# Weight remainders of an output projection: every fourth one moved from GpSimd to VectorE, with one semaphore per buffer place

**Profiler page.** The page is one execution under the profiler, slowest core; times in us unless marked ns, Lnnn a source line. Parts: engine busy times, 40 slices in busy tenths (PEclk is TensorE's granted clock), DMA queues, the critical chain, the costliest instruction groups (busy, mean ns, idle before and its releaser), DMA issues.

```text
span 3334.7 us, 29424 instructions
## 1 busy us (share of the span) xinstructions
PE 2560.5 (77%) x8831; PEld 1472.1 (44%) x8831; DVE 1816.5 (54%) x2776; ACT 596.6 (18%) x1125; POOL 1461.6 (44%) x1230
## 2 busy tenths in 40 slices
PE   8999867777777776767699998676777777777775
PEld 8987623333333332333399776232333333333332
DVE  6151655555555555555477315555555555555555
ACT  4433201000001000000154432010000010000001
POOL 7875443333333333333288553433333443333332
PEclk9999988888888888888899898888888888888888
DMA  7644999999999999999965349999999999999998
GB/s 236 183 160 138 351 397 422 422 422 422 422 422 422 421 420 417 404 414 413 357 205 177 125 141 359 394 422 421 421 406 410 415 422 420 414 422 422 420 422 336
DMA packets 249486, 1203.49 MB, mean 361 GB/s; under 512 B 24389, under 2 KB 108725, under 8 KB 117686
## 3 DMA queue, kind: packets, MB, share of 16 engines
q0 software_dynamic: 147456, 1073.81, 77.8%
q1 hardware_dynamic: 101942, 128.66, 12.1%
HBM read 1200.29 MB, written 2.10 MB: 361 GB/s over the span
## 4 chain that ended last, share of the span: by engine, by line
DMA 57%; PE 26%; issue 9%; DVE 5%; ACT 1%; POOL 0%; POOLq 0%; DVEq 0%; ACTq 0%; SPq 0%
DMA proj<-in_peer_u,experts 54%; PE ps L698 7%; PE ps L486 5%; PE ps L488 5%; PE ps L487 5%; DMA raw<-in_peer_w_q 2%; DVE proj L1272 2%; PE ps L640 2%; DMA vring<-in_peer_v,experts 1%; PE ps L480 1%; DVE proj L1072 1%; PE ps L648 0%; DVE proj L1069 0%; POOL vring L428 0%; PE ps L601 0%
## 5 line engine op out<-in xcount | busy, mean ns | idle before, releaser
L698 PE MATMUL ps<-vring,scratch 128*128 128x512 f32 x3968 | 1789.3, 612 | 696.8 <-ACT scratch L915 658.9
L698 PEld LDWEIGHTS ps<-vring,scratch 128*128 128x128 f32 x3968 | 773.7, 197 | 1712.4 <-issue 1665.7
L1272 DVE CUSTOM_DVE_ANT_0 proj<-proj,ps 128x2048 f32<-128x2048 f32 x448 | 1024.9, 2288 | 901.3 <-DMA proj<-in_peer_u,experts 875.5
L412 POOL DMA_INDIRECT proj<-in_peer_u,experts x512 | 490.9, 959 | 1227.6 <-DVE dots L1272 964.6
L428 POOL DMA_INDIRECT vring<-in_peer_v,experts x512 | 496.9, 971 | 461.7 <-PE ps L698 292.3
L391 POOL TENSOR_TENSOR w_low<-raw,w_high 128x1024 fp32r<-128x1024 f32 x192 | 469.5, 2448 | 159.5 <-ACT w_high L749 158.9
L749 ACT ACTIVATE w_high<-raw 128x1024 fp32r<-128x1024 f32 x192 | 203.9, 1064 | 313.4 <-PE ps L488 313.1
L486 PE MATMUL ps<-zT_high,w_high 128*128 128x256 f32 x896 | 255.7, 285 | 0.0
L487 PE MATMUL ps<-zT_low,w_high 128*128 128x256 f32 x896 | 254.3, 284 | 0.0
L488 PE MATMUL ps<-zT_high,w_low 128*128 128x256 f32 x896 | 254.3, 284 | 0.0
L1272 DVE CUSTOM_DVE_ANT_0 proj<-proj,xn 128x2048 f32<-128x2048 f32 x64 | 146.7, 2292 | 123.5 <-DMA proj<-in_peer_u,experts 123.5
(11 more groups left out here) (166 smaller groups left out, 1362.3 us busy)
## 6 DMA issues: line engine op xcount, KB each, us to landing
raw<-in_ev_w_in SPq DMA_DIRECT2D x64, 512.0 KB, 3.8
raw<-in_od_w_in SPq DMA_DIRECT2D x64, 512.0 KB, 3.7
raw<-in_ev_w_out SPq DMA_DIRECT2D x32, 512.0 KB, 4.2
raw<-in_peer_w_q SPq DMA_DIRECT2D x32, 512.0 KB, 4.4
raw<-in_od_w_out SPq DMA_DIRECT2D x32, 512.0 KB, 4.1
proj<-in_peer_u,experts POOLq DMA_INDIRECT x512, 16.7
vring<-in_peer_v,experts POOLq DMA_INDIRECT x512, 17.9
h<-in_x SPq DMA_DIRECT2D x2, 1024.0 KB, 5.9
```

Source lines behind the costliest of these rows:

```text
L412: g.indirect_dma_start(out=uslot[j % USLOTS], out_offset=None, in_=peer_u.rearrange("l e d -> (l e) d"), in_offset=bass.IndirectOffsetOnAx ...
L698: last = mm(ps[:, 4 * b + q, :], diag[:, j, :], vslot[j % VSLOTS][:, q * BANK:(q + 1) * BANK], start=False, stop=False)
L1272: v.tensor_tensor_reduce(out=slot, in0=slot, in1=tokens, scale=1.0, scalar=0.0, op0=ALU.mult, op1=ALU.add, accum_out=dots[:, j:j + 1]).the ...
```

**Old kernel.**

| what | us |
|---|---|
| median of 3 runs (3333.11 to 3334.1) | 3333.59 |
| the profiled execution, its own time | 3337.36 |
| span of its profile | 3334.7 |
| TensorE busy in the span | 2560.5 |
| VectorE busy | 1816.5 |
| GpSimd busy | 1461.6 |
| ScalarE busy | 596.6 |
| GpSimd subtractions L391, 192 of them | 469.5 |

**Computes.**

```python
# x: (1, 256, 2048) float32; w_in: 2048 x 4096; w_out: 2048 x 2048; two layers
z = rms_norm(h, mix_norm_g[layer])
p = z @ w_in[j]
if layer % 2 == 0:                 # layer 0: pooling mixer and short gated convolution
    xa, bg, cg, hb = jnp.split(p, 4, axis=-1)
    ya = pool_mixer(xa, ev_pool_w[j], ev_pool_scale[j])
    yb = bg * causal_dwconv(cg * hb, ev_conv_w[j])
    mix = jnp.concatenate([ya, yb], axis=-1) @ ev_w_out[j]
else:                              # layer 1: spatial gating and conformer convolution
    ...
    mix = jnp.concatenate([yc, yd], axis=-1) @ od_w_out[j]
h = h + mix
# 8 heads, 16 experts each, for every token: rows of u_tab and v_tab are gathered
h = h + peer_ffn(rms_norm(h, ffn_norm_g[layer]), ...)
...
out = rms_norm(h, final_norm_g)
```

**Change tried.** In the output projections (8 groups of four parts per layer) VectorE subtracts the part of place 3 of every group, in a loop that stands behind its activation splits; GpSimd subtracts places 0, 1 and 2. The input projections stay with GpSimd. Since two engines now finish remainders, the counter `low_done` becomes four, one for each place, and all who wait on it count rounds instead of parts. Four small memsets in place of one start the counters.

```diff
+DVE_QUARTER = 3
...
-        low_done = sem("low_done")
+        low_done = [sem(f"low_done{q}") for q in range(QUARTERS)]
...
-            def load_part(slot, n, src):
+            def load_part(slot, rounds, src):
-                sp.wait_ge(low_done, n + 1)
+                sp.wait_ge(low_done[slot % QUARTERS], rounds + 1)
...
                 g.tensor_tensor(w_low[:, m % PAIRS, :], raw[:, m, :], w_high[:, m % PAIRS, :].bitcast(F32),
-                                ALU.subtract).then_inc(low_done, 1)
+                                ALU.subtract).then_inc(low_done[m % QUARTERS], 1)
...
-                with pool.Fori(1, PARTS // RAW) as i:
+                with pool.Fori(1, IN_GROUPS * QUARTERS // RAW) as i:
                     for m in range(RAW):
                         low_half(m, i * RAW + (L * PARTS + m))
+                with pool.Fori(IN_GROUPS * QUARTERS // RAW, PARTS // RAW) as i:
+                    for m in range(RAW):
+                        if m % QUARTERS != DVE_QUARTER:
+                            low_half(m, i * RAW + (L * PARTS + m))
...
-                    pe.wait_ge(low_done, i + (parts_before + q + 1))
+                    pe.wait_ge(low_done[q], i + (parts_before // QUARTERS + 1))
...
-                        pe.wait_ge(low_done, RAW + L * PARTS + IN_GROUPS * QUARTERS + n + 1)
+                        pe.wait_ge(low_done[n % QUARTERS], (RAW + L * PARTS + n) // QUARTERS + IN_GROUPS + 1)
...
-            v.memset(token[:, 0:1], 0.0).then_inc(low_done, RAW)
+            for q in range(QUARTERS):
+                v.memset(below[:, q:q + 1], 0.0).then_inc(low_done[q], RAW // QUARTERS)
...
+                for group in range(OUT_GROUPS):
+                    n = L * PARTS + (IN_GROUPS + group) * QUARTERS + DVE_QUARTER
+                    dve.wait_ge(high_done, n + 1)
+                    v.tensor_tensor(w_low[:, DVE_QUARTER, :], raw[:, n % RAW, :],
+                                    w_high[:, DVE_QUARTER, :].bitcast(F32), ALU.subtract)\
+                        .then_inc(low_done[DVE_QUARTER], 1)
                 dve.wait_ge(pair_free, PAIRS + (L + 1) * PARTS)
```

More of the change, by code:

```diff
@@ L312, in _ @@
                         t, q = divmod(m, QUARTERS)
-                        load_part(m % RAW, m, win[:, 4 * q:4 * q + 4, t * WCOLS:(t + 1) * WCOLS])
+                        load_part(m % RAW, m // QUARTERS, win[:, 4 * q:4 * q + 4, t * WCOLS:(t + 1) * WCOLS])
                         if m == RAW - 1:
@@ L318, in _ @@
                             t, q = divmod(m, QUARTERS)
-                            load_part(m % RAW, i * GQ + m,
+                            load_part(m % RAW, i * (GQ // QUARTERS) + m // QUARTERS,
                                       win[:, 4 * q:4 * q + 4, bass.ds(i * SECTION + t * WCOLS, WCOLS)])
@@ L334, in _ @@
                                 sp.wait_ge(v_free, L * SLOTS_FREED_V - len(after))
-                        load_part(m % RAW, L * PARTS + m, win[:, 4 * q:4 * q + 4, at:at + WCOLS])
+                        load_part(m % RAW, (L * PARTS + m) // QUARTERS, win[:, 4 * q:4 * q + 4, at:at + WCOLS])
                         if m == RAW - 1:
@@ L341, in _ @@
                         for m in range(RAW):
-                            load_part(m, i * RAW + (L * PARTS + IN_GROUPS * QUARTERS + 2 * n + m),
+                            load_part(m, i * (RAW // QUARTERS) + (L * PARTS + IN_GROUPS * QUARTERS + 2 * n + m) // QUARTERS,
                                       wout[:, bass.ds(i * (RAW // 2) + (first + m // 2), 1),
@@ L354, in _ @@
                     if m < RAW:
-                        sp.wait_ge(low_done, (L + 1) * PARTS + m + 1)
+                        sp.wait_ge(low_done[m % QUARTERS], ((L + 1) * PARTS + m) // QUARTERS + 1)
                     else:
@@ L538, in _ @@
                             pe.wait_ge(tile_out, i * 4 + (t + 1))
-                            channel_bank(t, RAW + t * QUARTERS, i * 4 * QUARTERS)
+                            channel_bank(t, RAW + t * QUARTERS, i * 4)
                     pe.wait_ge(shared_in, 16)
@@ L564, in _ @@
                             high, low = (w[:, q, :].rearrange("p (k c) -> p k c", c=WCOLS) for w in (w_high, w_low))
-                            pe.wait_ge(low_done, RAW + L * PARTS + (8 + t) * QUARTERS + q + 1)
+                            pe.wait_ge(low_done[q], (RAW + L * PARTS) // QUARTERS + 8 + t + 1)
                             for b in range(BLOCKS):
```

**Estimate beforehand.** The prediction took TensorE to bound the output projections, so only the 2.0 us saved at the start of layer 0's projection counted: 3333.6 - 2.0 = 3331.6 us, range 3328.5 to 3335.0.

**Effect.** Faster: a run takes 0.57% less time than it did.

| | before | after |
|---|---|---|
| median, us (4 runs each) | 3333.85 (3333.11 to 3337.86) | 3315.93 (3315.05 to 3316.04) |
| ratio, 95% interval | | 0.9943 (0.9926 to 0.9960) |
| span of the profile, us | 3334.7 | 3312.8 |

The kernel became 17.9 us faster; the interval of the ratio allows 13 to 25 us. The forecast was 3331.6 us, with 3335.0 to 3328.5 as its range.

What follows compares the result with a forecast made beforehand.

Steps and rivals of the forecast that it cites:

- TensorE bounds the output projection: Output projections: TensorE busy all 20 us, GpSimd 17.73; taking 16 subtractions (38 us) from GpSimd shortens nothing inside the two loops.
- Layer 0's projection starts 2.0 us earlier: Start of layer 0's output projection: without part 3's subtraction on GpSimd, VectorE's second multiply is not stretched, saving 2.0 us.
- VectorE's subtraction takes an estimated 1.2 us and hides: Layer 0's output projection: VectorE does part 3 behind its splits, about 225 us; TensorE needs it only after three parts.
- Nothing is gained in layer 1: Layer 1's output projection: VectorE idles until ScalarE releases it at 1888.81; its next operation, 0.69 us, is not stretched.
- The strongest slower case: Output projections: stretched engines and queued weight loads starve TensorE 0.5 us in each of 16 groups, 3341.6 us; slower chance 0.05.
- All that follows moves by the same 2 us: Rest of the kernel after layer 0's projection start: everything shifts by the 2 us saved, giving 3331.6 us.
- A chance of 0.91 for within 0.2%: Whole kernel's time: 0.91 for a change within 0.2%, against 0.04 for faster and 0.05 for slower by over 0.2%.

**Why the prediction was wrong.**

The main cause of the measured 17.9 us is not the moved work but the length of VectorE's program ahead of its gather loops, which sets where these loops lie in the blocks in which code is fetched. VectorE's code comes to the chip in blocks: 8,192 bytes for each fetch in the records, and 128 instructions by the places of the pauses. Four loops over gathered rows, of 285 VectorE instructions each, follow the output projections. In the kernel before, two of them happen to lie across four blocks, and after each taken branch (the jump back to the loop's top) VectorE stood 5.4 to 5.7 us. In each such iteration five code fetches appear that the good iterations do not have. Four such iterations took 164 us each instead of 159.1. The change adds 11 instructions before layer 0's loops and 8 more in layer 1, and both loops come to lie across three blocks. With the kernel before merely padded by 19 idle wait instructions, the ratio to the kernel before was 0.9947 (0.9931 to 0.9964), the change's own being 0.9943; with the changed kernel padded by 110, so that both loops lie badly again, it was 0.9995 (0.9986 to 1.0005). Padded by 5, with one of the two loops still bad, the kernel before came to 0.9973 (0.9963 to 0.9983), and padded by 50, which makes the other two loops bad instead, to 1.0000 (0.9990 to 1.0009).

Point by point:

- *TensorE bounds the output projection, so a quarter less work for GpSimd shortens nothing inside it.* Right. TensorE is busy 20 of 20 us before and after, with 90 matmuls each, while GpSimd fell from 17.73 to 12.96 us.
- *Layer 0's projection starts 2.0 us earlier, because GpSimd's subtraction of part 3 no longer stretches a VectorE multiply beside it.* Right at its place. The pair of multiplies went from 4.71 to 2.74 us and TensorE's wait from 7.0 to 5.0 us. It did not carry whole to the projection's end: TensorE came back to work earlier in a stretch of 6.8 us at a granted clock of 0.50, and wait and projection together took 95.1 us with the moved subtraction (95.2 in the padded form) against 95.8 to 96.6 us in the four kernels without it. At the end of the kernel this cannot be told from noise: the changed kernel padded back to the bad places is 0.05% below the kernel before, with an interval from 0.14% below to 0.05% above. The kernel before padded by 19 had the same span as the changed one, 3312.8 us, with TensorE's wait still at 7.0 us.
- *VectorE's subtraction takes an estimated 1.2 us and hides.* Right: 1.22 us, and TensorE never waited for it.
- *Nothing is gained in layer 1.* Right for its output projection: the wait at its start is 4.8 us before and after. Wrong for the layer, whose first gather loop lost two pauses.
- *The strongest slower case, weight loads that starve TensorE in each group.* It did not happen; TensorE has no wait inside the loops.
- *All that follows moves by the same 2 us, 3333.6 - 2.0 = 3331.6.* This is the step that failed. Only 0.6 to 1.5 us of the 2.0 outlasted the projection itself, but that is the small part. The step took the gather stage, of which the diff touches no line, to be unchanged, but every VectorE instruction added ahead of it moves its loops to other places in the code blocks. It left out a term of 4 x 4.9 = 19.6 us by the two profiles; the change as timed gave 17.9 us in all.
- *A chance of 0.91 for within 0.2%.* Much too sure. The profile of the kernel before held the warning: 23.4 us in which VectorE's dot product, four times, waited for nothing that the profile shows, while the loop with the same body over the other half of the tokens had none. A pause of that kind hangs on code, and any edit to that engine's program can remove or create it.

That the padding waits cost nothing themselves is seen from the 3312.8 us of the kernel with 19 of them. Two things stay open. One is why the pause is 5.4 to 5.7 us in two of the loops and 6.2 to 6.3 us in the other two, when the padding by 50 makes these bad; the first have a second pause of 1.7 to 2.9 us where the block ends 3 to 13 instructions into the body, the others, where it ends 19 or 25 in, have none. The other is which rule keeps a body across four blocks from staying on the chip.

**What to carry to other kernels.**

Before a forecast for an edit that adds or drops instructions on an engine, look in its waits for long "issue" times right after a loop's branch, and count where the loops behind the edit will lie. A body that fits into three code blocks at one place may need four at another, and here that was worth 5 us for each iteration. When a gain comes out in a stage the edit does not touch, first try the kernel before with idle instructions alone: padding is the control experiment that separates layout from idea.

**What the runs showed of the hardware.**

- VectorE's code came in fetches of 8,192 bytes (128 instructions, from the places of the pauses). A loop of 285 instructions across four blocks took five fetches in an iteration, and VectorE stood 5.4 to 6.3 us after the taken branch; across three blocks the next instruction came 0.2 to 0.3 us after it. In six traces all 7 loops across four blocks stood, and none of the 17 across three. The counts of code packets follow it: 31, 41 and 51 or 52 for none, one and two such loops. The Trainium skill, "Runtime: NRT & Kernel Launch", section "Instruction fetch mechanics", warns of a taken branch to code outside a window of two pages. The runs here agree that such a branch can wait for code, but not on the window: loops across three of the measured blocks never waited.
- Not all of a pause is lost: VectorE stood 5.82 and 2.93 us after one branch, and the iteration grew by only 4.9 us. In the kernel after, VectorE waited 1.39 us for a gather at the first of these places, so part of the pause falls on time that was idle anyway.
- Beside GpSimd's subtractions (two in 5.27 us), VectorE's 128x256 multiply took 2.36 us instead of 0.37 (half of 4.71 and of 0.74 us).
- TensorE's granted clock fell to 0.50 (1.2 GHz) while it stood idle in its wait of 7.0 or 5.0 us, and stayed there for 6.8 us, in all six traces. Ending the wait 2.0 us sooner put more of its work into that stretch (5.8 and 6.1 us of it against 3.3 to 4.8), and the projection then took 90.0 and 90.2 us against 88.8 to 89.6.
